# Zeroing unselected attention blocks on VectorE with broadcast limits in place of penalty products on TensorE

## The chip, the cores and the metric

One Trainium2 chip, eight cores, each computing one batch element on its own. The metric is the device time in microseconds of the slowest core. Nothing is exchanged between cores.

## The reference

One decoder layer on x (8, 2048, 1024). One input projection feeds three groups of heads: an mLSTM, a block-sparse causal attention (MoBA) with rotary, and a cross-attention on 256 memory tokens. Their gated outputs go through one output projection (2048 wide to 1024), a residual and a LayerNorm. The change touches the MoBA group (4 heads of 128, blocks of 256 keys). Each query sees its own block causally and, of the blocks fully in the past, the three with the largest gate:

```python
k_mean = jnp.mean(k_blocks, axis=3)
gate = jnp.einsum('bhtd,bhnd->bhtn', qh, k_mean)
gate = jnp.where(fully_past, gate, -jnp.inf)
_, sel = lax.top_k(gate, n_sel)            # n_sel = 3
s_past = jnp.einsum('bhqd,bhqnkd->bhqnk', q_c, k_sel) * scale
p = jax.nn.softmax(jnp.concatenate([s_past, s_own], axis=-1), axis=-1)
```

## The kernel before, in words

A core's 2048 queries are four groups T of 512. All engines walk one list of events, PLAN, made by make_plan; each engine takes the events that concern it, in that order, and waits on semaphores. The function weave mixes a main list and a fill list by their costs: the fill entry is put in as soon as its share of the fill's cost lags behind the main list's.

The first part (until some 385 us) is the mLSTM with most projections. The attention part runs T = 0 to 3. For each T the items are, per head, two memory blocks of 128 keys (kind "m"), and then, per head, two halves of each key block n = 0 to 2T (kind "w", 512 queries wide) and the last key block (kind "n"). Each item has an event "sc" (TensorE: keys by queries into PSUM, line 764 for "w"; ScalarE: exponential into one of four slots E, line 1010) and an event "pv" (TensorE: four products of 129 columns with the values, line 800, which wait for the exponential). "sc" of item i+2 comes before "pv" of item i. At a head's end "on" normalises on VectorE (lines 1269 and 1277) and "ot" transposes on TensorE (line 812).

The fill of T=2 is the gating tiles za 2, zc 3, za 3 (lines 626, 903 and 1136: TensorE, tanh on ScalarE, a product on VectorE) and then the output rows 4 to 7; that of T=3 is the rows 8 to 11. A row i of 128 queries is two halves of four quarters "O" (line 843, four products each); after the fourth, VectorE adds the residual and takes statistics (lines 1306, 1308), "ln1" aggregates, and "ln2", two quarters into the next row, scales the row by lines 1322 and 1327. Rows 12 to 15 follow after T=3. SP loads and stores the rows.

For T = 2 and 3 more than three blocks can be past, and a selection is needed (for T < 2 all past blocks count). "sg" gates (16 tiny products, line 822), "smax" takes maxima of eight (line 1293), "spen" turns them into a penalty of 0 or -30000 for each query and block, "sT" transposes it (line 830) and ScalarE copies it (line 1024) into SELT, 8 blocks by 512 queries per head. In "sc" a second product adds the row of block n to all 128 keys, with a constant esel that picks row n (line 766); for the half of the queries that lie past the own block it is 256 wide (line 770). The exponential then gives zero.

The selection of T=2 is woven into queries(3) and tiles zc 2 ahead of T=2; that of T=3 is spread between the output quarters of rows 4 to 7. SELT was cleared by two memsets on GpSimd at the event "kmb" (lines 1500 and 1501).

Of the kernel before, what the change touches and what calls it, by code (L numbers as in the profile page):

```python
# [13 lines left out]
P = 128  # L14
# [4 lines left out]
LN_EPS = 1e-5  # L19
SC128 = 128.0 ** -0.5  # L20
# [93 lines left out]
def make_plan():  # L114
# [151 lines left out]
    for T in range(4):  # L266
        sel = []
        if T in (1, 2):
            sel = [(0.8, ("sg", T + 1))] + [(0, ("smax", T + 1, k)) for k in range(4)] + [(0, ("spen", T + 1))]
            sel += [(0.3, ("sT", T + 1, h)) for h in range(4)]  # L270
# [26 lines left out]
        main += [(0.3, ("ot", g)) for _, g in dens]  # L297
        fill = []
        if T == 0:
            fill += tiles("za", 1) + tiles("zc", 1) + [(0, ("ldx", 7))]  # L300
        elif T == 1:
            sel2, sel = [({"sg": 2.0, "smax": 1.5, "spen": 5.0, "sT": 1.0}[e[0]], e) for _, e in sel], []
        elif T == 2:
            fill += tiles("za", 2) + tiles("zc", 3) + tiles("za", 3) + [(0, ("ldcat", 2))]
        else:
            fill.append((0, ("ldcat", 3)))
        if T > 0:
            o = []
            for i in range(4 * T - 4, 4 * T):
                o += osl(i)  # L310
            o += [(0, ("ln2", 4 * T - 1))] + ([(0, ("ldcat", T))] if T == 1 else [])
            if sel:
                step = len(o) // (len(sel) + 1)
                o2 = []
                for k in range(len(o)):
                    o2.append(o[k])
                    if k % step == step - 1 and k // step < len(sel):
                        o2.append(sel[k // step])
                o = o2
            fill += o  # L320
# [10 lines left out]
def build_nc(counts):  # L331
# [25 lines left out]
    wob_d = nc.dram_tensor("wob_s", [P, 16, 1024], BF16, kind="Internal").ap()  # L357

# [9 lines left out]
    with ExitStack() as es:  # L368
# [28 lines left out]
        esel = sb("esel", [P, 8, P], BF16)  # L397
# [76 lines left out]
        SELT = [view(84224, [P, 4, 512]), view(154032, [P, 4, 512])]  # L474

# [27 lines left out]
        lnv, lna = sig("lnv"), sig("lna")  # L503
        tanh = sig("tanh")
# [21 lines left out]
        def own_parts(idx):  # L526
# [9 lines left out]
            return [(2 * n + half, 0, (0, 1, 2, 3), False)]  # L536

# [60 lines left out]
        with nc.Block() as block:  # L598
            @block.tensor
            def _(pe):  # L600
# [144 lines left out]
                def scores(idx):  # L745
# [8 lines left out]
                    elif kind == "w":  # L754
# [4 lines left out]
                        selw = n < 2 * T and T >= 2  # L759
                        own = n == 2 * T  # L760
                        if T >= 2:
                            w.wait_ge(*bank.is_free(("sT", T, h)))
                        lo = own_parts(idx)[0][1]
                        mm = pe.matmul(ps[b][:, lo:512], KA[:, h, sl128[kc]], qa[:, h, lo:512], start=True, stop=not (selw or own))  # L764
                        if selw:
                            mm = pe.matmul(ps[b][:], esel[:, n, :], SELT[T % 2][:, h, :], start=False, stop=True)  # L766
                        if own:
                            mm = pe.matmul(ps[b][:, lo:lo + P], ident[:], triA[:], start=False, stop=T < 2)
                            if T >= 2:
                                mm = pe.matmul(ps[b][:, 256:512], esel[:, n, :], SELT[T % 2][:, h, 256:512], start=False, stop=True)  # L770
# [9 lines left out]
                def values(idx):  # L780
# [5 lines left out]
                    w.wait_ge(*bank.is_free(("s", idx)))  # L786
                    w.wait_ge(*pads["va"])
# [96 lines left out]
            def _(act):  # L884
# [136 lines left out]
                def sel_turn(T, h):  # L1021
                    w.wait_ge(*bank.is_full(("sT", T, h)))
                    w.wait_ge(*pads["selt"])
                    act.copy(SELT[T % 2][0:8, h, :], ps[BANK["sT", T, h]][:].bitcast(BF16)[0:8, 0:512]).then_inc(*bank.freed(("sT", T, h)))

# [40 lines left out]
            def _(dve):  # L1066
# [228 lines left out]
                def sel_penalty(T):  # L1295
# [3 lines left out]
                    dve.tensor_scalar(SELB, GSB, -1.0, 30000.0, ALU.add, ALU.mult).then_inc(*gscore.inc("pen", T))  # L1299
# [45 lines left out]
                for ev in PLAN:  # L1345
# [47 lines left out]
            def _(pool):  # L1393
# [72 lines left out]
                for t in (ones32, one1, U32, triT, triA, esel):  # L1466
                    pool.memset(t[:], 1.0).then_inc(*consts.inc("one", t.name))
# [5 lines left out]
                band(esel[:], [[1, 8], [0, P]], 0, ALU.is_equal)  # L1473
# [10 lines left out]
                for ev in PLAN:  # L1484
# [11 lines left out]
                    elif kind == "kmb":  # L1496
                        w.wait_ge(*bank.is_full(("vm", 1, 0)))
                        w.wait_ge(*bank.is_full(("tr", 3, 3)))
                        w.wait_ge(*outm[3, 3, 1])
                        pool.memset(SELT[0], 0.0).then_inc(*pads.inc("selt0"))  # L1500
                        pool.memset(SELT[1], 0.0).then_inc(*pads.inc("selt"))
# [9 lines left out]
            def _(sp):  # L1511
# [36 lines left out]

                def store_row(i):
# [20 lines left out]
                for ev in PLAN:  # L1570
# [15 lines left out]
                    elif kind == "ldcat":  # L1586
                        load_out(*a)
                    elif kind == "ldln":
# [71 lines left out]
```

## Time and profile before

| | before |
|---|---|
| median of three runs | 722.51 us (720.4 to 727.32) |
| profiled execution | 719.3 us |
| its slowest core (6), first to last instruction | 717.8 us |
| its other cores | 707.6 to 717.0 us |
| TensorE busy | 643.5 us (90%) |
| VectorE busy | 427.9 us (60%) |
| ScalarE busy | 356.7 us (50%) |
| GpSimd busy | 163.6 us (23%) |

The span is that of the slowest core; the profiled execution's own time is 1.5 us more. Busy times are sums of instructions on one engine. A product's duration runs from its start to its modelled end and overlaps with the next one, so that its cost on TensorE is read from start to start. The granted clock is given in tenths or as a share of 2.4 GHz.

### The profile page before, as it was taken

How to read it: one execution, taken by the hardware profiler on the slowest of the kernel's cores; microseconds unless marked ns; L12 is line 12 of the kernel's file. 1: busy time of each engine (PE TensorE's matmuls, PEld its weight loads, DVE VectorE, ACT ScalarE, POOL GpSimd, SP SyncE). 2: the span in 40 equal slices, each digit the busy share in tenths (PEclk: the TensorE clock that was granted, in tenths of full speed). 3: DMA queues.
4: the chain of work that ended last, by engine and by line, in shares of the span. 5: the costliest groups of instructions: out<-in, count | busy, mean ns of one | idle time of the engine just before them, and what ended most of it. 6: DMA issues, size and time to landing. Idle time of an engine off the chain costs nothing.

```text
span 717.8 us, 14222 instructions; the slowest of 8 cores (707.6 to 717.8 us)
## 1 busy us (share of the span) xinstructions
PE 643.5 (90%) x4464; PEld 358.8 (50%) x4464; DVE 427.9 (60%) x984; ACT 356.7 (50%) x676; POOL 163.6 (23%) x201
## 2 busy tenths in 40 slices
PE   5989999898999979887979859998899998999895
PEld 5545556454555555543534524554355554555542
DVE  5213667997669567985655517666442554633467
ACT  0366448374768685432565625451565453655510
POOL 8101213374235324673235000022100000000000
PEclk9999999999999999998998979999999998999999
DMA  9954437329975469499454999334301112211132
GB/s 111 151 102 60 60 43 121 58 40 191 138 96 83 119 89 119 60 183 161 68 89 87 275 227 176 101 137 89 59 1 59 60 59 89 89 60 59 60 147 88
DMA packets 46984, 72.94 MB, mean 102 GB/s; under 512 B 6592, under 2 KB 37568, under 8 KB 45760
## 3 DMA queue, kind: packets, MB, share of 16 engines
q0 software_dynamic: 37552, 36.18, 37.4%
q1 hardware_dynamic: 9360, 35.85, 15.5%
q8 instruction: 39, 0.64, 0.3%
q14 instruction: 33, 0.27, 0.1%
HBM read 93.52 MB, written 18.87 MB: 157 GB/s over the span
## 4 chain that ended last, share of the span: by engine, by line
PE 64%; DMA 13%; DVE 11%; issue 5%; ACT 3%; POOL 2%; DVEq 0%; SPq 0%; ACTq 0%; POOLq 0%
PE ps L632 20%; PE ps L843 14%; DMA arena<-w_in 6%; PE ps L626 5%; DMA arena<-catm_s 4%; PE ps L800 4%; PE ps L643 3%; PE ps L764 3%; DMA arena<-w_kv 2%; PE ps L766 2%; PE ps L731 1%; PE ps L719 1%; DVE arena L1277 1%; DVE arena L1116 1%; DVE arena L1115 1%
## 5 line engine op out<-in xcount | busy, mean ns | idle before, releaser
L632 PE MATMUL ps<-arena 128*128 128x512 bf16 x896 | 233.9, 381 | 2.3 <-DVE arena L1195 1.6
L1010 ACT ACTIVATE arena<-ps 128x512 bf16<-128x512 f32 (+1 forms) x176 | 100.7, 578 | 90.1 <-PE ps L766 37.8
L843 PE MATMUL ps<-arena 128*128 128x512 bf16 x512 | 129.8, 387 | 5.2 <-DMA arena<-catm_s 4.0
L632 PEld LDWEIGHTS ps<-arena 128*128 128x128 bf16 x896 | 82.0, 99 | 58.3 <-issue 6.0
L626 PE MATMUL ps<-arena 128*128 128x512 bf16 x384 | 105.1, 386 | 5.0 <-DMA arena<-w_in 2.9
L843 PEld LDWEIGHTS ps<-arena 128*128 128x128 bf16 x512 | 48.7, 99 | 54.8 <-issue 10.4
L1433 POOL TENSOR_TENSOR arena<-arena 128x512 bf16<-128x512 f32 x32 | 40.6, 1269 | 143.9 <-DVE arena L1116 138.7
L800 PEld LDWEIGHTS ps<-arena 128*128 128x128 bf16 x672 | 51.5, 98 | 35.0 <-issue 0.8
L800 PE MATMUL ps<-arena 128*128 128x129 bf16 x672 | 66.4, 221 | 0.0
L1306 DVE SCALAR_TENSOR_TENSOR arena<-arena,ps 128x512 f32<-128x512 f32 x32 | 21.9, 685 | 74.2 <-PE ps L843 74.1
L1205 DVE SCALAR_TENSOR_TENSOR arena<-arena,ps 128x257 f32<-128x257 f32 x120 | 52.4, 479 | 22.0 <-PE ps L719 20.9
L969 ACT CAST arena<-ps 128x512 bf16<-128x512 f32 x64 | 37.1, 586 | 44.5 <-PE ps L697 35.9
L1439 POOL CAST arena<-arena 128x514 bf16<-128x514 f32 x60 | 37.8, 631 | 87.0 <-PE ps L731 78.6
L924 ACT CAST arena<-ps 128x512 bf16<-128x512 f32 (+1 forms) x60 | 34.6, 579 | 34.2 <-PE ps L632 28.2
L1136 DVE SCALAR_TENSOR_TENSOR arena<-arena,ps 128x512 bf16<-128x512 f32 x32 | 21.9, 687 | 49.8 <-ACT arena L903 49.7
L626 PEld LDWEIGHTS ps<-arena 128*128 128x128 bf16 x384 | 34.5, 99 | 32.3 <-issue 8.6
L764 PE MATMUL ps<-arena 128*128 128x512 bf16 (+1 forms) x128 | 47.7, 372 | 0.0
L1446 POOL TENSOR_TENSOR arena<-arena 128x512 bf16<-128x512 f32 x32 | 36.7, 1166 | 30.0 <-DVE arena L1247 29.9
L1397 POOL DMA_DIRECT2D arena<-w_in x23 | 20.9, 909 | 79.2 <-PE ps L632 52.9
L1002 ACT ACTIVATE arena<-arena 128x256 bf16<-128x256 f32 x64 | 33.2, 590 | 9.8 <-DVE arena L1237 6.3
L985 ACT COPY arena<-ps 128x257 f32<-128x257 f32 x64 | 23.8, 372 | 26.2 <-PE ps L731 22.4
L1277 DVE SCALAR_TENSOR_TENSOR arena<-ps,arena 128x128 bf16<-128x128 f32 x128 | 36.0, 344 | 1.1
(160 smaller groups left out, 958.4 us busy)
## 6 DMA issues: line engine op xcount, KB each, us to landing
arena<-w_in POOLq DMA_DIRECT2D x19, 1024.0 KB, 10.9
arena<-x SPq DMA_DIRECT2D x16, 512.0 KB, 3.6
arena<-xT POOLq DMA_DIRECT2D x7, 1024.0 KB, 24.0
y<-arena SPq DMA_DIRECT2D x14, 512.0 KB, 2.7
wob_s<-w_out POOLq DMA_DIRECT2D x8, 512.0 KB, 9.9
catm_s<-arena SPq DMA_DIRECT2D x4, 1024.0 KB, 9.3
arena<-wob_s SPq DMA_DIRECT2D x1, 4096.0 KB, 26.4
arena<-catm_s SPq DMA_DIRECT2D x4, 1024.0 KB, 5.6
```

The costliest lines, as they stand in the source:

```text
L626: mm = pe.matmul(ps[b][:], X[j % 2][:, kc, sl128[c]], WR[sl][:, kc, :], start=kc == 0, stop=kc == 7)
L632: mm = pe.matmul(ps[b][:], WR[sl][:, kc, cs], X[xslot(kind, j)[1]][:, kc, :], start=kc == 0, stop=kc == 7)
L764: mm = pe.matmul(ps[b][:, lo:512], KA[:, h, sl128[kc]], qa[:, h, lo:512], start=True, stop=not (selw or own))
L800: mm = pe.matmul(ps[b][:, o:o + 129], E[:, idx % 4, lo + k * P:lo + (k + 1) * P], v, start=quarter % 2 == 0 and (idx, kc) == first, stop=q ...
L843: mm = pe.matmul(ps[b][:], src, WO[:, kc, half * 512:(half + 1) * 512], start=kc == 0, stop=kc == 15)
L969: act.copy(dst, src).then_inc(*bank.freed(("U", i, u)))
L1010: act.activation(out=E[:, idx % 4, lo:hi], in_=ps[BANK["s", idx]][:, lo:hi], func=AF.Exp, scale=SC128).then_inc(*bank.freed(("s", idx)))
L1205: dve.scalar_tensor_tensor(C32[:, h, dc, 0:257], C32[:, h, dc, 0:257], WX[i // 4 % 2][:, 48 + n:49 + n], ps[BANK["D", i, h, dc]][:, 0:257] ...
L1277: stt = dve.scalar_tensor_tensor(ON[:, g % 2, sl128[quarter]], views[b][:, quarter % 2, 0:128], RD[:, g % 2, quarter:quarter + 1], Z[T][:, ...
L1433: pool.tensor_tensor(dst, RT1, RT2, ALU.add).then_inc(*rot.inc(*key))
L1439: pool.tensor_copy(CBF[:, h, :, 0:257], C32[:, h, :, 0:257]).then_inc(*cbf.inc(i, h))
L1446: pool.tensor_tensor(CATM[j % 2][:, c, :], TG[:, ec, :], CATM[j % 2][:, c, :], ALU.mult).then_inc(*outm.inc(j, h, ec))
```

## The change

The penalty products and esel go. "spen" now makes a limit: the largest bfloat16 for a selected block and 0 for another. "selst" (SP) writes SELT to a DRAM tensor, "mkl" (SP) loads for one head the limits of blocks 0 to 2T, broadcast to all 128 partitions, into one of three former weight slots. VectorE takes the minimum of E and the limits in place, after the exponential; "pv" waits for it. On VectorE this stands at the next item's "sc". For the own key block only queries 256 to 511 are treated. The memsets of SELT go. The selection of T=3 is spread over the gating tiles of T=2, whose order is now za 2, za 3, zc 3.

```diff
             it = items[idx]
+            if it[0] == "w" and T >= 2 and it[3] == 2 * T and it[4] == 1 and 4 * T + it[2] < 13:
+                main.append((0, ("mkl", 4 * T - 8 + it[2] + 3)))
...
-            fill += tiles("za", 2) + tiles("zc", 3) + tiles("za", 3) + [(0, ("ldcat", 2))]
+            fill += tiles("za", 2) + tiles("za", 3) + [(0, ("mkl", 1))] + tiles("zc", 3) + [(0, ("mkl", 2)), (0, ("ldcat", 2))]
...
             if sel:
-                step = len(o) // (len(sel) + 1)
...
+                z, n = fill, len(fill) // len(sel)
+                fill = [x for k in range(len(sel)) for x in z[k * n:(k + 1) * n] + [sel[k]]] + z[len(sel) * n:]
...
+        def mask_of(idx):
+
+            kind, T, h, n, half = ITEMS[idx]
+            if T < 2 or kind != "w":
+                return None
+            return 4 * (T - 2) + h, n, 256 if n == 2 * T else 0
...
-                        if selw:
-                            mm = pe.matmul(ps[b][:], esel[:, n, :], SELT[T % 2][:, h, :], start=False, stop=True)
...
-                            if T >= 2:
-                                mm = pe.matmul(ps[b][:, 256:512], esel[:, n, :], SELT[T % 2][:, h, 256:512], start=False, stop=True)
+                            mm = pe.matmul(ps[b][:, lo:lo + P], ident[:], triA[:], start=False, stop=True)
...
                     w.wait_ge(*bank.is_free(("s", idx)))
+                    if mask_of(idx):
+                        w.wait_ge(*masked[idx])
...
-                    dve.tensor_scalar(SELB, GSB, -1.0, 30000.0, ALU.add, ALU.mult).then_inc(*gscore.inc("pen", T))
+                    dve.tensor_scalar(SELB, GSB, BF16_MAX, None, ALU.mult).then_inc(*gscore.inc("pen", T))
+
+                def mask(idx):
+                    m, n, lo = mask_of(idx)
+                    e = E[:, idx % 4, lo:512]
+                    w.wait_ge(*d_mk[m % 3][m])
+                    w.wait_ge(*bank.is_free(("s", idx)))
+                    dve.tensor_tensor(e, e, MASK[m % 3][:, n, lo:512], ALU.min).then_inc(*masked.inc(idx))
...
+                    elif kind == "sc" and a[0] and mask_of(a[0] - 1):
+                        mask(a[0] - 1)
...
-                        pool.memset(SELT[0], 0.0).then_inc(*pads.inc("selt0"))
-                        pool.memset(SELT[1], 0.0).then_inc(*pads.inc("selt"))
...
+                def spill_selection(T):
+                    for h in range(4):
+                        w.wait_ge(*bank.is_free(("sT", T, h)))
+                    sp.dma_start(out=sel_d[T - 2].rearrange("h (n t) -> n h t", n=8), in_=SELT[T % 2][0:8, :, :]).then_inc(*d_sel.inc(T))
+
+                def load_mask(m):
+                    T, h = 2 + m // 4, m % 4
+                    w.wait_ge(*d_sel[T])
+                    if m == 0:
+                        w.wait_ge(*bank.is_full(("qc", 3, 3)))
+                    elif m == 1:
+                        w.wait_ge(*bank.is_full(("za", 3, 3)))
+                    elif m == 2:
+                        w.wait_ge(*bank.is_full(("zc", 3, 3)))
+                    else:
+                        w.wait_ge(*masked[max(k for k in range(len(ITEMS)) if mask_of(k) and mask_of(k)[0] == m - 3)])
+                    n = (2 * T + 1) * 512
+                    sp.dma_start(out=MASK[m % 3].rearrange("p n t -> p (n t)")[:, 0:n], in_=sel_d[T - 2, h:h + 1, 0:n].partition_broadcast(P)).then_inc(*d_mk[m % 3].inc(m))
```

## Rows read from the trace of the kernel before

**Rows 1.** The head of the page.

```profile
span 717.8 us, 14222 instructions; the slowest of 8 cores (707.6 to 717.8 us)
```

**Rows 2.** Stretches, core 6: busy us (count) of PE, PEld, DVE, ACT, POOL; clock; DMA.

```profile
520.00:600.00 80.00, 78.36 (x568) 43.18 (x567) 35.64 (x93) 41.62 (x77) 0.00 (x0) 1.00 0.15 54
608.00:678.00 70.00, 69.00 (x542) 40.47 (x541) 27.52 (x65) 42.56 (x79) 0.00 (x0) 0.99 0.20 72
```

**Rows 3.** Timeline in T=3: start us, us, engine, line, operation, [idle before].

```profile
623.14 0.38 PE L764 MATMUL ps<-arena 128*128 128x512 bf16 x1
...
623.41 0.69 DVE L1306 SCALAR_TENSOR_TENSOR arena<-arena,ps 128x512 f32<-128x512 f32 x1 [4.82 <-PE ps L843]
623.57 0.39 PE L800 MATMUL ps<-arena 128*128 128x129 bf16 x4
623.79 0.38 PE L764 MATMUL ps<-arena 128*128 128x512 bf16 x1
623.88 1.26 ACT L1010 ACTIVATE arena<-ps 128x512 bf16<-128x512 f32 x2 [0.92 <-PE ps L766]
...
624.20 0.69 DVE L1308 BATCH_NORM_STATS2 arena<-arena 128x6 f32<-128x512 f32 x1
...
624.45 1.03 PE L843 MATMUL ps<-arena 128*128 128x512 bf16 x4
...
625.31 1.29 DVE L1322 SCALAR_TENSOR_TENSOR arena<-arena 128x1024 f32<-128x1024 f32 x1
625.32 0.38 PE L764 MATMUL ps<-arena 128*128 128x512 bf16 x1
...
626.77 1.28 DVE L1327 SCALAR_TENSOR_TENSOR arena<-arena 128x1024 f32<-128x1024 f32 x1 [0.17 <-DVE arena L1322]
```

**Rows 4.** The penalty products' line, and a score product in T=2's timeline.

```profile
L766 PE MATMUL ps<-arena,esel x80: 379/379/379, 527.2 to 674.7; 128*128 128x512 bf16 x80
...
528.53 0.38 PE L764 MATMUL ps<-arena 128*128 128x512 bf16 x1
```

**Rows 5.** Groups of VectorE by form: busy us, mean ns, idle before.

```profile
L1343 DVE TENSOR_TENSOR arena<-ident,convw_s 128x512 bf16<-128x512 bf16 x8 | 4.9, 685 | 0.5 <-POOL ident L1461 0.5
...
L1079 DVE CAST arena<-arena 128x512 f32<-128x512 int32 x4 | 1.7, 419 | 0.0
```

**Rows 6.** Timeline: two handovers between engines, with a normalising step.

```profile
523.27 0.60 ACT L903 ACTIVATE arena<-ps 128x512 f32<-128x512 f32 x1 [0.56 <-PE ps L626]
...
523.98 0.69 DVE L1136 SCALAR_TENSOR_TENSOR arena<-arena,ps 128x512 bf16<-128x512 f32 x1 [1.88 <-ACT arena L903]
...
601.64 0.22 DVE L1269 RECIPROCAL arena<-ps 128x2 f32<-128x2 f32 x2
601.91 1.13 DVE L1277 SCALAR_TENSOR_TENSOR arena<-ps,arena 128x128 bf16<-128x128 f32 x4
...
603.18 0.59 PE L812 MATMUL ps<-ident,arena 128*128 128x128 bf16 x4 [2.89 <-DVE arena L1277]
```

**Rows 7.** DMA issues (KB each, median us to landing); the last selection copy.

```profile
arena<-x SPq DMA_DIRECT2D x16, 512.0 KB, 3.6
...
arena<-ln_g SPq DMA_DIRECT2D x1, 512.0 KB, 8.5
...
512.62 0.57 ACT L1024 COPY arena<-ps 8x512 bf16<-8x512 bf16 x1 [0.52 <-PE ps L830]
```

**Rows 8.** GpSimd's memset; a stretch as in rows 2; the wait for catm_s.

```profile
386.66 1.80 POOL L1500 MEMSET arena<- 128x2048 bf16 x1
...
388.00:392.00 4.00, 3.04 (x24) 1.59 (x22) 1.96 (x7) 2.32 (x5) 3.10 (x3) 1.00 0.95 241
...
423.69 1.86 PE L843 MATMUL ps<-arena 128*128 128x512 bf16 x4 [4.02 <-DMA arena<-catm_s]
```

**Rows 9.** Stretches of core 6 behind the end of T=2, as in rows 2.

```profile
604.00:606.00 2.00, 1.60 (x5) 0.58 (x5) 1.50 (x2) 1.38 (x4) 0.00 (x0) 0.50 0.00 0
606.00:610.00 4.00, 4.00 (x20) 1.83 (x18) 0.47 (x3) 1.68 (x3) 0.00 (x0) 0.59 0.33 131
```

More of the change, by code:

```diff
@@ L19 @@
 LN_EPS = 1e-5
+BF16_MAX = 255.0 * 2.0 ** 120
 SC128 = 128.0 ** -0.5
@@ L269, in make_plan @@
             sel = [(0.8, ("sg", T + 1))] + [(0, ("smax", T + 1, k)) for k in range(4)] + [(0, ("spen", T + 1))]
-            sel += [(0.3, ("sT", T + 1, h)) for h in range(4)]
+            sel += [(0.3, ("sT", T + 1, h)) for h in range(4)] + [(0, ("selst", T + 1))]
         if T == 0:
@@ L301, in make_plan @@
         elif T == 1:
-            sel2, sel = [({"sg": 2.0, "smax": 1.5, "spen": 5.0, "sT": 1.0}[e[0]], e) for _, e in sel], []
+            sel2, sel = [({"sg": 2.0, "smax": 1.5, "spen": 5.0, "sT": 1.0, "selst": 0.0}[e[0]], e) for _, e in sel] + [(0.0, ("mkl", 0))], []
         elif T == 2:
-            fill += tiles("za", 2) + tiles("zc", 3) + tiles("za", 3) + [(0, ("ldcat", 2))]
+            fill += tiles("za", 2) + tiles("za", 3) + [(0, ("mkl", 1))] + tiles("zc", 3) + [(0, ("mkl", 2)), (0, ("ldcat", 2))]
         else:
@@ L312, in make_plan @@
             if sel:
-                step = len(o) // (len(sel) + 1)
[L314 to L319, printed above, removed]
+                z, n = fill, len(fill) // len(sel)
+                fill = [x for k in range(len(sel)) for x in z[k * n:(k + 1) * n] + [sel[k]]] + z[len(sel) * n:]
             fill += o
@@ L396, in build_nc @@
         triA = sb("triA", [P, P], BF16)
-        esel = sb("esel", [P, 8, P], BF16)
         one1 = sb("one1", [P, 1], F32)
@@ L474, in build_nc @@
         SELT = [view(84224, [P, 4, 512]), view(154032, [P, 4, 512])]
+        MASK = [WR[k] for k in range(3)]
         def sig(name, step=1):
@@ L503, in build_nc @@
         lnv, lna = sig("lnv"), sig("lna")
+        d_sel, d_mk = sig("d_sel", 16), [sig("d_mk%d" % k, 16) for k in range(3)]
+        masked = sig("masked")
         tanh = sig("tanh")
@@ L758, in scores @@
                         w.wait_ge(*consts["last"])
-                        selw = n < 2 * T and T >= 2
                         own = n == 2 * T
-                        if T >= 2:
-                            w.wait_ge(*bank.is_free(("sT", T, h)))
                         lo = own_parts(idx)[0][1]
-                        mm = pe.matmul(ps[b][:, lo:512], KA[:, h, sl128[kc]], qa[:, h, lo:512], start=True, stop=not (selw or own))
-                        if selw:
-                            mm = pe.matmul(ps[b][:], esel[:, n, :], SELT[T % 2][:, h, :], start=False, stop=True)
+                        mm = pe.matmul(ps[b][:, lo:512], KA[:, h, sl128[kc]], qa[:, h, lo:512], start=True, stop=not own)
                         if own:
-                            mm = pe.matmul(ps[b][:, lo:lo + P], ident[:], triA[:], start=False, stop=T < 2)
-                            if T >= 2:
-                                mm = pe.matmul(ps[b][:, 256:512], esel[:, n, :], SELT[T % 2][:, h, 256:512], start=False, stop=True)
+                            mm = pe.matmul(ps[b][:, lo:lo + P], ident[:], triA[:], start=False, stop=True)
                     else:
@@ L1022, in sel_turn @@
                     w.wait_ge(*bank.is_full(("sT", T, h)))
-                    w.wait_ge(*pads["selt"])
+                    if T == 3:
+                        w.wait_ge(*outm[3, 3, 1])
                     act.copy(SELT[T % 2][0:8, h, :], ps[BANK["sT", T, h]][:].bitcast(BF16)[0:8, 0:512]).then_inc(*bank.freed(("sT", T, h)))
@@ L1465, in _ @@
                 load_weights(2)
-                for t in (ones32, one1, U32, triT, triA, esel):
+                for t in (ones32, one1, U32, triT, triA):
                     pool.memset(t[:], 1.0).then_inc(*consts.inc("one", t.name))
@@ L1587, in _ @@
                         load_out(*a)
+                    elif kind == "selst":
+                        spill_selection(*a)
+                    elif kind == "mkl":
+                        load_mask(*a)
                     elif kind == "ldln":
```

6 lines of the change are left out of this document (1 added, 5 removed).

## The prediction, made before the changed kernel was run

> **What bounds the kernel now.** The page's head gives the span, 717.8 us on the slowest core, 707.6 on the fastest [rows 1]. Busy shares over all of it say nothing of a stage, so I read the stretches of core 6 in which the penalty products run. From 520 to 600 us (query group T=2) TensorE is busy 78.4 of 80 us, from 608 to 678 us (T=3) 69.0 of 70 us, while VectorE has 35.6 and 27.5 us of work and ScalarE about 42 in each [rows 2]. TensorE sets the time there, so what is taken off it counts, if nothing behind it becomes late. Then the timeline of a piece of T=3 shows the order of work [rows 3]. One attention block is a score product, a penalty product and four value products: the scores start at 623.14, the values at 623.57, the next block at 623.79. From start to start that is 0.43 us for two wide products, 0.215 each, and 0.22 for the four value products. A quarter of an output row is 0.87 us (624.45 to 625.32), and comes about every second block in T=3. In T=2 each block has about 0.86 us of other products: scores at 527.0 (0.215 before the first penalty product) and 528.53 are 1.52 us apart [rows 4].
>
> **What is removed.** 80 penalty products of 512 columns [rows 4] and, on the query blocks' own keys, 16 of 256. The row's 379 ns is latency of pipelined products; their worth is the spacing, 0.215 us, and half of it, 0.107 (an estimate), for the narrow ones: 80 x 0.215 + 16 x 0.107 = 18.9 us. T=2 has 32 and 8 of them (7.7 us), T=3 48 and 8 (11.2 us). All of it is on the path, as TensorE never idles there.
>
> **What is added on VectorE.** 80 minima of 512 columns and 16 of 256, between ScalarE's exponential and the value products. Before has no such instruction. The bounds are 0.685 us (the 2-byte two-input product of line 1343) and 0.419 us (the copy of line 1079) [rows 5]. Line 1343 has the operation and type, but reads each convolution weight 128 times over; line 1079 reads and writes contiguous 4-byte elements in SBUF. The minimum's operands are contiguous in SBUF too and half as wide, so it is nearest to line 1079: I take 0.42. That makes about 16 us in T=2 and 23 in T=3; VectorE's sum (52 of some 80, 51 of some 70) stays under TensorE's, so load alone does not bound.
> The row at 685 ns would make the sum below 735. The Trainium skill (Vector Engine (DVE) Microarchitecture Reference, 5.1) has two-source operations on 2-byte operands at two elements a cycle, but at one where one element is read repeatedly; VectorE: DVE Perf Modes gives such a 512-column operation, as an estimate, (256+151)/0.96 = 424 ns, by which the sum stays at 723.5. Line 1343's 685 ns agrees with the exception; no row here shows the fast case.
>
> **The chain and its slack.** From the start of a block's scores: exponential starts after 0.53 us (623.35 to 623.88) and takes 0.60 [rows 3]; ScalarE to VectorE 0.11 (523.27+0.60 to 523.98), VectorE to TensorE 0.14 (601.91+1.13 to 603.18) [rows 6]. With the minimum: 0.53+0.60+0.11+0.42+0.14 = 1.80 us. The plan issues the values of block i after the scores of block i+2. After the change a block costs TensorE 0.435 us, so in T=3, with one output quarter between, the values are due 2 x 0.435 + 0.865 + 0.215 = 1.95 us after the scores. Slack 0.15 us for the first block of a pair; the second waits for ScalarE (exponentials 0.63 apart, scores 0.435 apart) and misses by 0.05, about 24 times: 1.2 us. In T=2 the values are due 2.8 to 3.7 us after the scores, slack 1.0 to 1.9 us.
>
> **What delays the minima.** VectorE runs in plan order, and the minimum of block i stands at the scores of block i+1, behind any output, row or normalising step put before them; TensorE's values wait for it. I walked the plan's order of T=3, three patterns:
> Outputs. Lines 1306 and 1308 start 0.28 us after the quarter's last product (623.13 to 623.41) and take 1.48 [rows 3]; the minimum is done and seen 0.28+1.48+0.42+0.14 = 2.32 us after it. Where the quarter falls just before the next scores (rows 8.1, 9.0, 10.1), values are due after 0.22+0.22+0.215 = 0.65: 1.67 lost each, 5.0. Where another quarter lies between (9.1, 10.0, 11.0) they are due after 1.73: 0.6 each, 1.8. Two outputs (8.0, 11.1) have no minimum behind them.
> Row scaling. Lines 1322 and 1327 hold VectorE 2.74 us (625.31 to 628.05) [rows 3]. Starting as the previous minimum ends (1.66), they let the next be seen 1.66+2.74+0.56 = 4.96 us after the earlier block's scores; the values of rows 8 and 9 are due at 2.38 and 3.68, losing 2.6 and 1.3; row 10, just behind a normalising step, 1.9. Together 5.8.
> Normalising. Two reciprocals and four products, 1.4 us (601.64 to 603.04) [rows 6], four times with minima behind: 0.4 each, 1.6.
> T=3: 1.2+5.0+1.8+5.8+1.6 = 15.4 us lost against 11.2 gained.
> In T=2 the slack covers an output (2.32 against 2.6 or more). Row scaling exceeds it by 0.8, three times; one output without a quarter behind it 0.6; four gating tiles, whose product on VectorE waits for ScalarE's tanh, 0.25 each: 4.0 against 7.7.
>
> **What moves and the DMAs.** The selection of T=3 (16 tiny products, 16 maxima, four transposes, four copies of 0.56 us on ScalarE) goes from between T=2's output quarters to its gating tiles. Work is the same; its maxima leave the output quarters, its copies join tanh on ScalarE, where the slack above takes them. I cost it at nothing; without that slack, the four copies would be 2.2 us. On SP come two spills (32 KB) and eight broadcasts (640 or 896 KB). Transfers of this size land in 3.6 us (512 KB) to 8.5 us (the broadcast of 512 KB, on a loaded queue) [rows 7], so 4.5 to 11 us for 640 KB. The first is needed some 13 us after the last selection copy (513 us [rows 7], first T=2 penalty product 527.2 [rows 4]); the second, released by the last gating tile of its slot, some 7.6 us later (five blocks of 1.3 us and the exponential); the others are issued two heads (13 us or more) ahead. Nothing, or 3 us at the slow rate. SP's row stores stand behind these waits, but a row buffer is reused a whole row later, so I charge nothing; one row late would cost about one output, 1.5 us.
> Two memsets of 1.80 us on GpSimd vanish ahead of an xT transfer [rows 8]. Its queue is then saturated until catm_s lands, for which TensorE waits 4.02 us. The DMA engines are 95% busy from 388 to 392 us, so up to 3.5 us earlier issue can bring it 0 to 1.5 us forward: I take 1. The memset and select of the constant esel lie at the start of GpSimd, beside VectorE's set-up: nothing.
>
> **The sum.** -18.9 (products) + 15.4 (T=3) + 4.0 (T=2) - 1.0 (memsets) = -0.5. Waits of up to 2.6 us also risk TensorE's clock: TensorE idled before 603.18 us for 2.89 [rows 6], and at 604 to 606 us the granted clock is 0.50 (1.2 GHz), at 606 to 610 us 0.59 [rows 9]: 2 x 0.50 + 4 x 0.41 = 2.6 us of work lost. I add half a drop and a little, 1.5 us: +1.0. The profiled execution took 719.3 us (span 717.8), the median of the three is 722.5, so the forecast is 722.5 + 1.0 = 723.5 us.
>
> **Rivals.** (a) The waits are half what I walked, since VectorE's long steps fall in its idle gaps: 723.5 - 9.7 = 713.8; with none, 704. For it: VectorE had idled 4.8 us before the output at 623.41 [rows 3]. Against: plan order fixes who stands behind whom. 0.22.
> (b) The minimum takes 0.685, 0.27 more. The second of a pair's minima is then seen 0.53+0.60+0.11+2x0.685+0.14 = 2.75 us after the pair's first scores, with its values due at 0.435+1.95 = 2.39: 0.37 late, 24 times, 8.9 in place of 1.2; 0.27 at some 12 long steps is 3.2; T=2 1. Together +12, 735.5. This is the slower case; it decides from about 0.56 us, half-way between the bounds, where +6 takes it past 1%. 0.15.
> (c) The clock falls in three of the long waits: three drops of 2.6 us, +8: 731.5. For it: the drop above; against: the waits are mostly shorter than that 2.89 us. The Trainium skill (TensorE: Matmul & The Clock Gate, Part 1) says that the gate opens by activity and closes in idleness; this trace agrees, with the 0.50 above. 0.13.
> (d) A broadcast is late in T=2: +3, 726.5. 0.08.
> Forecast itself 0.42, its own range 717 to 730.
>
> **Chances and range.** Within 1% of before (about what a measurement can tell) is 715.3 to 729.7. Slower: (b), (c) and the forecast's upper edge, 0.33. Faster: most of (a), 0.22. The rest 0.45. The range 711 to 737 reaches half-way into (a) and takes in (b); about 0.2 is outside.
>
> **What would show it.** Minima at 0.42 or 0.69 us; TensorE idle before value products, released by VectorE, some 14 us in T=3 and 4 in T=2; those waits behind lines of outputs and row scaling; T=3 longer and T=2 shorter than before; catm_s waited for 3 us. I am wrong if T=3 has few such idles, or if value products wait for DMA.

## The result and the profile after

| | before | after |
|---|---|---|
| median of 20 runs each | 724.99 us | 728.31 us |
| profiled execution | 719.3 us | 728.9 us |
| slowest core | 717.8 us (core 6) | 727.3 us (core 2) |
| TensorE busy | 643.5 us | 633.9 us |
| VectorE busy | 427.9 us | 459.4 us |

The changed kernel takes 1.0041 times as long as before (95% interval 1.0022 to 1.006): 3.0 us more. The medians are of all 20 runs; the ratio leaves out those in which one die was slowed at a lower clock. The forecast was 723.5 us within 711 to 737, a change of +1.0 us, and within 1%. A second measurement of the same two kernels, the baseline of the experiments, gave 1.0036 (1.0011 to 1.006).

The head and the busy line of the page after, beside [rows 1]:

```profile
span 727.3 us, 14345 instructions; the slowest of 8 cores (715.6 to 727.3 us)
...
PE 633.9 (87%) x4368; PEld 349.8 (48%) x4368; DVE 459.4 (63%) x1080; ACT 353.8 (49%) x676; POOL 158.7 (22%) x197
```

The stretches of [rows 2], core 2 after:

```profile
520.00:600.00 80.00, 72.32 (x510) 38.19 (x509) 46.02 (x130) 42.92 (x81) 0.00 (x0) 0.98 0.32 104
608.00:678.00 70.00, 58.27 (x447) 32.93 (x448) 46.83 (x121) 38.30 (x76) 0.00 (x0) 0.95 0.23 87
```

TensorE was busy 78.4 and 69.0 us in these stretches of core 6; on core 2 it is now busy 72.3 and 58.3. It has less to do and waits instead. The sums of TensorE's waits from 360 us on say for whom (line waited at, engine and line waited for, us in total, times, longest). Core 2 after:

```profile
PE ps L815 <- DVE arena L1281: 18.2, 12, 3.0
PE ps L803 <- DVE arena L1310: 12.7, 11, 2.9
PE ps L846 <- DMA arena<-catm_s: 6.7, 1, 6.7
PE ps L634 <- DMA arena<-w_in: 5.3, 2, 3.0
```

Core 2 before had 19.1 us in 14 waits in the first of these (lines 812 and 1277 there), nothing in the second, and no wait for catm_s. So two things are new: the value products (line 803) wait for the minimum (line 1310), 12.7 us on every core; and all eight cores now wait for catm_s, 2.7 to 6.7 us, where before only core 6 did [rows 8]. The waits for the weights w_in are not read: over the eight cores they sum to 19.3 us before, 29.4 after and 19.4 in the repeat of the changed kernel.

To place the time I split each core's execution at the first memory score of every T, and take the median of the eight cores (us; T=1 includes the first gating tiles and the selection of T=2). In every trace two cores lack some 13 to 16 of the 512 records of output products; there the first product of row 12 was found by its distance from the last value product.

| kernel | first part | T=1 | T=2 | T=3 | rows 12 to 15 |
|---|---|---|---|---|---|
| before | 384.5 | 88.3 | 90.5 | 78.1 | 37.2 |
| after | 388.4 | 94.0 | 89.8 | 78.3 | 37.2 |
| after, again | 384.2 | 93.4 | 90.3 | 78.1 | 37.2 |
| without penalty products | 386.3 | 88.4 | 84.9 | 68.2 | 36.7 |
| after, without minima | 383.9 | 92.4 | 83.6 | 68.7 | 36.8 |
| after, memsets back | 384.9 | 88.3 | 89.2 | 77.9 | 37.1 |
| before, memsets behind | 387.1 | 92.5 | 94.1 | 78.7 | 36.8 |
| after, xT held back (x6_late) | 387.6 | 91.1 | 90.2 | 78.0 | 37.4 |
| after, lag 3 | 386.3 | 92.8 | 88.3 | 76.0 | 37.1 |
| after, lag 3 and memsets | 383.5 | 88.2 | 87.1 | 75.7 | 37.1 |
| before, selection moved | 387.0 | 89.1 | 90.7 | 78.7 | 36.8 |

T=0 is 33.2 to 33.4 us in each. The first part varies by some 4 us between executions of one kernel (388.4 and 384.2), so differences there are not read. In T=2 and T=3, where the change was made, almost nothing changed (T=2 0.7 and 0.2 us less, T=3 0.2 and 0.0 more). The loss is in T=1, 5 us, long before the first minimum.

### The profile page after: what moved, and what is told of

The parts are those of the page before. It is cut to its first block, busy times and chain, and to the rows that moved or that the text cites. A ratio compares the mean times of both kernels' runs of the same rounds, so it can differ in the third digit from the quotient of the medians.

```text
span 727.3 us, 14345 instructions; the slowest of 8 cores (715.6 to 727.3 us)
## 1 busy us (share of the span) xinstructions
PE 633.9 (87%) x4368; PEld 349.8 (48%) x4368; DVE 459.4 (63%) x1080; ACT 353.8 (49%) x676; POOL 158.7 (22%) x197
## 4 chain that ended last, share of the span: by engine, by line
PE 59%; DMA 15%; DVE 12%; issue 7%; ACT 4%; POOL 2%; DVEq 1%; ACTq 0%; SPq 0%; POOLq 0%
PE ps L640 20%; PE ps L846 13%; DMA arena<-w_in 9%; PE ps L634 5%; DMA arena<-catm_s 4%; PE ps L803 4%; PE ps L651 3%; PE ps L769 3%; PE ps L739 1%; DVE arena L1251 1%; PE ps L727 1%; DVE arena L1317 1%; DVE km L1259 1%; DVE arena L1120 1%; DVE arena L1119 1%
## 5 line engine op out<-in xcount | busy, mean ns | idle before, releaser
L640 PE MATMUL ps<-arena 128*128 128x512 bf16 x896 | 237.1, 386 | 8.3 <-DMA arena<-w_in 6.5
L1013 ACT ACTIVATE arena<-ps 128x512 bf16<-128x512 f32 (+1 forms) x176 | 98.4, 578 | 92.7 <-PE ps L769 46.6
L846 PE MATMUL ps<-arena 128*128 128x512 bf16 x512 | 132.3, 392 | 7.9 <-DMA arena<-catm_s 6.7
L634 PE MATMUL ps<-arena 128*128 128x512 bf16 x384 | 105.9, 387 | 7.4 <-DMA arena<-w_in 5.3
L803 PE MATMUL ps<-arena 128*128 128x129 bf16 x672 | 66.4, 220 | 13.3 <-DVE arena L1310 12.7
L972 ACT CAST arena<-ps 128x512 bf16<-128x512 f32 x64 | 37.1, 587 | 39.1 <-PE ps L705 30.9
L1310 DVE TENSOR_TENSOR arena<-arena 128x512 bf16<-128x512 bf16 (+1 forms) x96 | 36.1, 394 | 22.9 <-ACT arena L1013 22.0
L1317 DVE SCALAR_TENSOR_TENSOR arena<-arena,ps 128x512 f32<-128x512 f32 x32 | 21.9, 685 | 37.4 <-PE ps L846 37.2
L1459 POOL TENSOR_TENSOR arena<-arena 128x512 bf16<-128x512 f32 x32 | 36.7, 1164 | 30.7 <-DVE arena L1251 30.6
L988 ACT COPY arena<-ps 128x257 f32<-128x257 f32 x64 | 23.7, 371 | 33.4 <-PE ps L739 27.9
L1005 ACT ACTIVATE arena<-arena 128x256 bf16<-128x256 f32 x64 | 33.2, 590 | 9.6 <-DVE arena L1241 6.3
```

What stands on the lines that cost most here:

```text
L634: mm = pe.matmul(ps[b][:], X[j % 2][:, kc, sl128[c]], WR[sl][:, kc, :], start=kc == 0, stop=kc == 7)
L640: mm = pe.matmul(ps[b][:], WR[sl][:, kc, cs], X[xslot(kind, j)[1]][:, kc, :], start=kc == 0, stop=kc == 7)
L803: mm = pe.matmul(ps[b][:, o:o + 129], E[:, idx % 4, lo + k * P:lo + (k + 1) * P], v, start=quarter % 2 == 0 and (idx, kc) == first, stop=q ...
L846: mm = pe.matmul(ps[b][:], src, WO[:, kc, half * 512:(half + 1) * 512], start=kc == 0, stop=kc == 15)
L972: act.copy(dst, src).then_inc(*bank.freed(("U", i, u)))
L1013: act.activation(out=E[:, idx % 4, lo:hi], in_=ps[BANK["s", idx]][:, lo:hi], func=AF.Exp, scale=SC128).then_inc(*bank.freed(("s", idx)))
```

## The experiments

Ratios are to the kernel before on the same chip, with 95% intervals.

| kernel | median us | before, us | ratio |
|---|---|---|---|
| after_again | 725.20 | 722.21 | 1.0036 (1.0011 to 1.0060) |
| memset_back | 721.80 | 722.21 | 0.9980 (0.9955 to 1.0006) |
| slow_min | 734.45 | 722.21 | 1.0171 (1.0142 to 1.0201) |
| lag3 | 718.92 | 722.21 | 0.9962 (0.9942 to 0.9981) |
| x6_late | 723.55 | 724.66 | 0.9989 (0.9962 to 1.0016) |
| no_penalty | 706.26 | 724.66 | 0.9761 (0.9720 to 0.9803) |
| lag3_x6_late | 715.18 | 724.66 | 0.9894 (0.9858 to 0.9930) |
| sel_moved | 721.70 | 724.66 | 0.9967 (0.9941 to 0.9993) |
| lag3_memset | 712.58 | 721.47 | 0.9883 (0.9850 to 0.9916) |
| lag3_split | 712.65 | 721.47 | 0.9872 (0.9841 to 0.9903) |
| memset_behind | 724.36 | 721.47 | 1.0049 (1.0023 to 1.0075) |
| no_minima | 706.77 | 721.47 | 0.9808 (0.9768 to 0.9848) |

### The baseline again

The changed kernel as it is.

> The changed kernel as it is, beside the kernel before on the same chip. If the loss of 0.4% is the attention stages' (waits on VectorE's minima eat the 18.9 us of products), groups T=2 and T=3 are together within 3 us of before and nothing else moves. If it is elsewhere, the part from the start of T=1 to the start of T=2 is longer than before on the same chip, by some 3 us or more, and T=2 with T=3 is 1 to 3 us shorter.

It came out at 1.0036, as in the result. All eight cores waited for catm_s again (2.6 to 5.6 us), and the minima's waits were again 12.7 us in 11.

### The memsets: put back, and moved behind in the kernel before

memset_back is the changed kernel with the two memsets on GpSimd where they were:

```diff
+                    elif kind == "kmb":
...
+                        w.wait_ge(*outm[3, 3, 1])
+                        pool.memset(SELT[0], 0.0).then_inc(*pads.inc("selt0"))
+                        pool.memset(SELT[1], 0.0).then_inc(*pads.inc("selt"))
```

> The changed kernel with the two GpSimd memsets of the selection tiles put back ahead of the xT transfer. The theory that was on record (an earlier xT transfer brings the load of catm_s forward) expects 1 us more than the changed kernel. The rival (the xT transfer, issued 3.5 us earlier, now competes with the weight load and catm_s and makes TensorE wait longer for catm_s) expects 1.5 to 3 us less than the changed kernel, and a wait for catm_s as long as before, about 4 us. If the memsets do nothing, it is as long as the changed kernel within 0.2%.

0.9980 against 1.0036: two memsets that compute nothing of use make the kernel 0.56%, 4.0 us, faster, more than the 1.5 to 3 us expected of the rival. T=1 is back at 88.3 us, and the waits for catm_s shrink to 0.7 to 2.1 us on three cores.

The order of the transfers shows why (SP's and GpSimd's timelines, core 2). Before:

```profile
387.43 0.32 SPq L1533 DMA_DIRECT2D catm_s<-arena  x1
...
387.47 1.80 POOL L1500 MEMSET arena<- 128x2048 bf16 x1
...
390.97 0.94 POOL L1397 DMA_DIRECT2D arena<-xT  x1
...
392.02 0.81 SPq L1577 DMA_DIRECT2D arena<-wob_s  x1
```

After:

```profile
391.52 0.94 POOL L1410 DMA_DIRECT2D arena<-xT  x1
...
391.65 0.32 SPq L1539 DMA_DIRECT2D catm_s<-arena  x1
...
397.98 0.33 SPq L1602 DMA_DIRECT2D arena<-wob_s  x1
398.36 0.85 SPq L1553 DMA_DIRECT2D arena<-catm_s  x1
```

SP may issue the wob_s load (4 MB) and the catm_s load (1 MB), which TensorE waits for, only when the catm_s store has landed. Between the store and the wob_s load, SP's queue also takes four loads of 512 KB: ln_g, ln_b and two rows of x. Before, xT came 3.54 us after that store was issued, held back by the memsets; after, 0.13 us ahead of it. The load of catm_s, once issued, takes longer to land: 25.7 to 30.2 us before (the longest on core 6, the one that waited), 29.4 to 32.8 after, 25.2 to 28.4 with the memsets back. Whether the store too lands later is not clear: from its issue to the issue of the wob_s load the median of the eight cores is 5.0 us before and 5.1 with the memsets back, 5.9 after, but 5.3 in the repeat of the changed kernel. Stretches of core 2 as in [rows 2], before:

```profile
396.00:400.00 4.00, 3.29 (x32) 2.19 (x32) 2.60 (x10) 2.16 (x4) 0.00 (x0) 1.00 1.15 347
400.00:404.00 4.00, 3.95 (x39) 2.62 (x38) 2.24 (x9) 3.19 (x6) 0.88 (x1) 1.00 1.15 335
```

After:

```profile
396.00:400.00 4.00, 2.56 (x20) 1.39 (x20) 2.09 (x9) 2.30 (x5) 0.00 (x0) 1.00 1.00 114
400.00:404.00 4.00, 3.36 (x33) 2.26 (x34) 2.59 (x9) 2.16 (x4) 0.00 (x0) 1.00 0.92 144
```

The DMA engines are nearly as busy (1.00 and 0.92 against 1.15), but move 114 and 144 GB/s in place of 347 and 335. The trace's record of single packets shows what fills them. xT moves in packets of 1 KB, the four loads of 512 KB in packets of 4 KB, catm_s in 8 KB and wob_s in 32 KB, and while both queues have work, they go about one for one (after, core 2, 404 to 408 us: 242 packets of xT, 244 of SP's). In the 12 us from the issue of the wob_s load, SP's queue moved 3.0 to 4.0 MB on seven cores before and 2.2 MB on core 6; after, 1.4 to 2.6 MB; with the memsets back, 2.4 to 4.0 MB. The Trainium skill (DMA: Bandwidth & Descriptors, Queues, rings and completion order) has each DMA engine go round its queues packet by packet; 242 against 244 agrees.

It is not the wob_s load itself that is slowed. From its first packet of 32 KB to the end of its last it takes 16.7 us before, 16.9 after and 16.2 with the memsets back (medians of the cores). But its first packet comes 10.7 us after the issue of the store before, 16.4 after, 15.0 in the repeat and 12.0 with the memsets back. Until then 129 packets of xT have gone before, 545 after, 685 in the repeat and 140 with the memsets back. So an earlier xT takes packet slots from the loads of 4 KB packets that stand ahead of wob_s in SP's queue, and wob_s and catm_s start later. Against packets of 32 KB the same one for one costs little (20 packets of 1 KB in 2 us).

memset_behind tries this on the kernel before: its memsets stay, but run after the issue of that xT transfer.

```diff
                         load_x(*a)
+                        if a[0] == 6:
+                            pool.memset(SELT[0], 0.0).then_inc(*pads.inc("selt0"))
+                            pool.memset(SELT[1], 0.0).then_inc(*pads.inc("selt"))
...
-                        pool.memset(SELT[0], 0.0).then_inc(*pads.inc("selt0"))
-                        pool.memset(SELT[1], 0.0).then_inc(*pads.inc("selt"))
```

> The kernel before with its two memsets behind the issue of the xT transfer in place of ahead of it; no other change. If the issue time of that transfer is the cause of the longer stretch from T=1 to T=2, this alone makes the kernel before 3 to 5 us slower, 1.004 to 1.007, with a wait for catm_s on most cores. If the loss needs something else of the change, it is the same as before.

xT is now issued 0.53 us after the store in place of 3.54. 1.0049: 3.5 us slower, with nothing else changed. All eight cores now wait for catm_s, 2.1 to 6.6 us, its load takes 29.0 to 33.0 us to land, and SP's queue moves 1.5 to 2.4 MB in those 12 us. Core 4's row of the waits:

```profile
PE ps L843 <- DMA arena<-catm_s: 6.6, 1, 6.6
```

The first packet of wob_s comes 15.8 us after the store, behind 605 packets of xT. So the memsets act through the time at which xT is issued, and the rest of the change has no part in it. T=1 is 92.5 us here against 88.3. T=2 is longer too in this execution, 94.1 against 90.5 us, and waits there for the weights w_in 1.9 to 5.0 us, against 1.9 to 2.8 before; the rest of that is open.

### The transfer of xT held back much further

x6_late lets the changed kernel's xT transfer wait until catm_s is loaded:

```diff
+                    if n == 6:
+                        w.wait_ge(*d_catl[0][0])
```

> The changed kernel, still without the memsets, but GpSimd issues the xT transfer only once catm_s has landed. The theory that the memsets did nothing but hold that transfer back behind the weight load expects the wait for catm_s to be gone on all cores, the stretch from T=1 to T=2 at 88 to 89 us in place of 93, and 4 to 5 us less than the changed kernel (ratio to before about 0.997). If the memsets acted in another way (on VectorE or on the clock), the time stays that of the changed kernel.

0.9989: 3.4 us faster than the changed kernel, less than with the memsets and less than the 4 to 5 us expected; T=1 is 91.1 us, not 88 to 89. No core waits for catm_s any more, but on five cores a value product waits instead (0.4 to 5.9 us) for the residual of an output row. Core 5, waits:

```profile
PE ps L634 <- DMA arena<-w_in: 6.3, 2, 5.0
PE ps L803 <- DVE arena L1317: 5.9, 1, 5.9
```

On core 5 VectorE's residual (line 1317) had itself idled 8.5 us for a row of x, which SP issued at 447.8 us and which was used at 456.95: xT and the weights behind it, now issued from 420 us on, keep the DMA engines full meanwhile (busy share 1.09 to 1.17 from 440 to 452 us). The wait for catm_s has moved in part to another load on SP's queue.

### The price of the minimum

slow_min has the same minimum in another form of instruction:

```diff
-                    dve.tensor_tensor(e, e, MASK[m % 3][:, n, lo:512], ALU.min).then_inc(*masked.inc(idx))
+                    dve.scalar_tensor_tensor(e, e, 1.0, MASK[m % 3][:, n, lo:512], ALU.mult, ALU.min).then_inc(*masked.inc(idx))
```

> The changed kernel with each minimum as a scalar_tensor_tensor, whose rows with this many elements run at 0.685 us in place of 0.417. My walk of the plan prices it at +11 us against the changed kernel: 9 in the pairs of T=3, 3 at the long steps, 1 in T=2 less what was late already. If VectorE has gaps enough to take the minima, it is within 3 us of the changed kernel.

VectorE's groups by form (busy us, mean ns, idle before), after:

```profile
L1310 DVE TENSOR_TENSOR arena<-arena 128x512 bf16<-128x512 bf16 x80 | 32.0, 417 | 18.6 <-ACT arena L1013 18.0
...
L1310 DVE TENSOR_TENSOR arena<-arena 128x256 bf16<-128x256 bf16 x16 | 4.4, 283 | 4.2 <-ACT arena L1013 4.0
```

slow_min:

```profile
L1310 DVE SCALAR_TENSOR_TENSOR arena<-arena 128x512 bf16<-128x512 bf16 x80 | 52.4, 683 | 12.9 <-ACT arena L1013 12.8
```

0.27 us more for each minimum costs 1.0171 - 1.0036 = 0.0135, or 9.8 us; the expectation had said 11, rival (b) 12 with the same 0.27. TensorE's direct waits for minima rise from 12.7 us in 11 to 19.4 in 22 on core 2. VectorE has room in both stretches (46.0 us of 80 and 46.8 of 70 after), so its load alone does not explain the waits; lag3, below, changes only the order and keeps the load. The Trainium skill (Vector Engine (DVE) Microarchitecture Reference, 5.1) counts two-tensor operations on 2-byte elements among those that do two elements a cycle; 417 ns, against 683 ns for the scalar form, agrees.

### The two sides taken apart

no_penalty is the kernel before without its penalty products; no_minima is the changed kernel without its minima, with selection, spills and broadcasts kept.

```diff
-                        if selw:
-                            mm = pe.matmul(ps[b][:], esel[:, n, :], SELT[T % 2][:, h, :], start=False, stop=True)
```

> The kernel before without the 96 penalty products and with nothing in their place: unselected past blocks are not zeroed, so that part of the computation is left out. My price of the products, 18.9 us, is the whole that the change could take: T=2 shorter by 7.7 and T=3 by 11.2 us. If TensorE was not the limit all along there, less comes out, 10 to 15 us.

```diff
-                    if mask_of(idx):
-                        w.wait_ge(*masked[idx])
...
-                    elif kind == "sc" and a[0] and mask_of(a[0] - 1):
-                        mask(a[0] - 1)
```

> The changed kernel with its selection, spills and broadcasts but without the minima: unselected past blocks are not zeroed, so that part is left out. Against no_penalty (0.9761 of before) it has the broadcasts, the moved selection and the early xT transfer (about +0.0056). If the broadcasts cost nothing, T=2 and T=3 are those of no_penalty within 1 us (84.9 and 68.9) and the ratio is 0.979 to 0.983. If SP's waits or the 6 MB of transfers cost time, T=3 is 2 us or more longer.

The products were worth 0.0239 x 724.66 = 17.3 us. The minima cost (1.0036 - 0.9808) x 722 = 16.5 us, give or take 3.4. The two kernels that have neither take 84.9 and 83.6 us in T=2, 68.2 and 68.7 us in T=3 (68.2, not 68.9 as the expectation has it, with all eight cores in the median), so spills and broadcasts show no cost there. The DMA issues after (KB each, median us to landing) answer the guess of 4.5 to 11 us:

```profile
arena<-sel_s SPq DMA_DIRECT2D x4, 896.0 KB, 6.2
arena<-sel_s SPq DMA_DIRECT2D x4, 640.0 KB, 4.2
```

In T=1 no_minima has 92.4 us, against 94.0 and 93.4 for the changed kernel: that loss has next to nothing to do with the minima.

### Scores one block further ahead

lag3 issues a value product three scores behind, for T of 2 and 3:

```diff
-        main += [(0.4, ("sc", idx)), (0.4, ("sc", idx + 1))]
+        lag = 3 if T >= 2 else 2
+        main += [(0.4, ("sc", idx + k)) for k in range(lag)]
...
-            if idx + 2 < end:
-                main.append((0.4, ("sc", idx + 2)))
+            if idx + lag < end:
+                main.append((0.4, ("sc", idx + lag)))
```

> The changed kernel with three scores ahead of the values in T=2 and T=3 in place of two. My theory (the loss is the time by which a minimum comes too late for values due two blocks later) expects TensorE's idle time in front of the values to fall from some 12 us to under 4, and 5 to 9 us less than the changed kernel. The rival (VectorE and ScalarE as a whole are what bounds T=3) expects no more than 2 us of gain, as a longer lead cannot mend a rate.

0.9962 against 1.0036: 5.3 us less. Against the repeat of the changed kernel T=2 is 2.0 us shorter and T=3 2.1. Waits of lag3's slowest core:

```profile
PE ps L816 <- DVE arena L1282: 23.1, 17, 3.0
...
PE ps L804 <- DVE arena L1311: 2.1, 3, 1.2
```

The waits for minima fell by 10.6 us (12.7 to 2.1), but those of a head's transposes for the normalising step rose by 4.9 (18.2 to 23.1). Net 5.7, close to the 5.3 measured. With the same work on VectorE and ScalarE the waits for minima fall to 2.1 us, so it is not the rate of these engines that costs them, but how late the minimum comes. Probably the last scores of a head, now earlier, are missing at its end, where they covered the normalising; that was not tried by itself.

lag3_x6_late has both edits:

> The changed kernel with three scores ahead of the values and with the late xT transfer: both causes mended. If they add, as different stretches should, it is 5.3 + 4 = 9 to 10 us faster than the changed kernel, ratio to before 0.990 to 0.992. If the clock or the DMA work takes some of it back, 0.994 or more.

0.9894: it is 0.0068 below lag3, as x6_late is 0.0047 below the changed kernel; the two gains add, within the intervals. lag3_memset joins lag3 and the memsets instead:

> The changed kernel with three scores ahead of the values and with the two memsets put back ahead of the xT transfer. Both causes are mended, in different stretches: lag3 alone gave 0.9962 and memset_back 0.998 where the changed kernel is at 1.0036, so the sum is 1.0036 - 0.0074 - 0.0056 = 0.9906 of before, 0.988 to 0.993, with T=1 at 88.3 us (89.5 with the late xT transfer).

0.9883, 8.4 us below the kernel before, which is clearly less than both kernels take. Nothing waits for catm_s. The kernel before with scores three ahead was not run; it has no wait of value products that a longer lead could remove, but that is argued, not shown.

lag3_split is lag3_memset with the second row-scaling operation (line 1338 after) of rows 4 to 6 and 8 to 10 put behind the next minimum:

```diff
                     dve.scalar_tensor_tensor(xr, xr, MV4[:, k, 0:1], LNG, ALU.subtract, ALU.mult).then_inc(*lnv.inc("g", i))
+                    late.append(i)
+                    if not (4 <= i <= 6 or 8 <= i <= 10):
+                        row_finish(late.pop())
...
                         mask(a[0] - 1)
+                        if late:
+                            row_finish(late.pop())
```

> As lag3_memset, but in rows 4 to 6 and 8 to 10 the second step of the row scaling (1.28 us) runs after the next minimum in place of before it. If what is left of the waits is row scaling in front of a minimum, the 2.1 us that lag3 still waits for minima are gone and it is 1 to 2 us faster than lag3_memset. If the rest is the wait for normalising at the heads' ends, nothing changes, within 0.2%.

Waits of its slowest core:

```profile
PE ps L816 <- DVE arena L1282: 24.1, 17, 3.0
...
PE ps L804 <- DVE arena L1311: 1.1, 2, 0.8
```

The minima's waits lose 1.0 us, the normalising waits gain 1.0. The times, 712.65 and 712.58, can't be told apart.

### The moved selection alone

sel_moved is the kernel before with the selection of T=3 spread over the gating tiles of T=2 in place of the output quarters.

```diff
-                step = len(o) // (len(sel) + 1)
...
+                z, n = fill, len(fill) // len(sel)
+                fill = [x for k in range(len(sel)) for x in z[k * n:(k + 1) * n] + [sel[k]]] + z[len(sel) * n:]
```

> The kernel before with the one change that the selection of T=3 stands between the gating tiles of T=2 in place of between its output quarters. I costed the move at nothing: within 0.2% of before, T=2 within 1 us. If the four copies on ScalarE beside tanh find no slack, or if the maxima between output quarters had cost something, 1 to 2 us more or less, all of it in T=2.

0.9967 (0.9941 to 0.9993): the move alone gains some 2.4 us, a little more than the 0.2% expected, and the interval nearly reaches 1. The profiled execution shows it nowhere: T=1 is 89.1 us and 88.3 before, T=2 90.7 and 90.5, T=3 78.7 and 78.1.

## Which steps of the prediction held, and which failed

The time came inside the range, within 1% of before as forecast, but in part by luck: four terms missed by 1.6 to 5.0 us and partly cancelled. Of the signs named, the minimum's 0.42 us and TensorE's waits behind outputs and row scaling came, though 8.8 us in T=3 where some 14 were named; catm_s was waited for 2.7 to 6.7 us, not 3. T=3 was to be 4.2 us longer and T=2 3.7 us shorter; neither moved by more than 0.7.

**Products removed: -18.9 us forecast, -17.3 (14.3 to 20.3) measured.** In no_penalty, T=2 is 5.6 us shorter (7.7 forecast) and T=3 9.9 (11.2). The spacing from start to start gave nearly the right price, but "TensorE never idles there" was a misreading: the kernel before waits 4.5 us in T=2 and 3.4 in T=3 for the normalising step (core 0). Without the products these waits are 5.4 and 4.5 us, so 2.0 us of what was removed came back as waiting.

**The minimum at 0.42 us: 0.417 measured**, and 0.283 for the narrow ones. The contiguous copy of [rows 5] was the right neighbour; rival (b) falls. Which of the differences from line 1343 decides, the weight read 128 times over or another, no run separates.

**T=3's waits: 15.4 us forecast, 9.4 measured** (78.1, repeated, against 68.7 us). This term of the sum was mis-sized. The direct waits, 8.8 us, show by how much, one by one; timeline of T=3, core 2 after:

```profile
631.04 0.39 PE L803 MATMUL ps<-arena 128*128 128x129 bf16 x4 [1.41 <-DVE arena L1310]
...
638.90 0.33 PE L803 MATMUL ps<-arena 128*128 128x129 bf16 x3 [1.89 <-DVE arena L1310]
...
642.17 0.39 PE L803 MATMUL ps<-arena 128*128 128x129 bf16 x4 [1.47 <-DVE arena L1310]
```

Four more follow, of 0.32, 0.89, 1.35 and 1.42 us, at 651.32, 656.76, 668.15 and 676.92. What VectorE did ahead of each sorts them. Ahead of the second it scaled a row:

```profile
635.82 1.28 DVE L1333 SCALAR_TENSOR_TENSOR arena<-arena 128x1024 f32<-128x1024 f32 x1
...
637.27 1.28 DVE L1338 SCALAR_TENSOR_TENSOR arena<-arena 128x1024 f32<-128x1024 f32 x1 [0.17 <-DVE arena L1333]
```

Outputs right before scores: 1.41, 1.47 and 1.35, where I had three of 1.67 (4.2 against 5.0). Outputs with a quarter between: 0.32 once, where I had 0.6 three times. Row scaling: 1.89, 0.89 and 1.42, where I had 2.6, 1.3 and 1.9 (4.2 against 5.8). The 1.2 us for the second of a pair and the 1.6 us for normalising did not come at all; the waits for the normalising itself even went from 19.1 to 18.2 us. I had added each delay as if the engines were otherwise abreast. My reading is that a wait puts TensorE back against ScalarE and VectorE, so that the next is smaller; no run takes that apart.

**T=2's waits: 4.0 us forecast, 6.7 measured** (90.3, repeated, against 83.6 us). The direct waits are 3.9 us, near the forecast, but 2.9 of them are one wait that I had not seen. Timeline, core 2 after:

```profile
575.71 1.28 DVE L1333 SCALAR_TENSOR_TENSOR arena<-arena 128x1024 f32<-128x1024 f32 x1
...
577.16 1.28 DVE L1338 SCALAR_TENSOR_TENSOR arena<-arena 128x1024 f32<-128x1024 f32 x1 [0.17 <-DVE arena L1333]
577.55 0.60 ACT L1013 ACTIVATE arena<-ps 128x512 bf16<-128x512 f32 x1 [0.74 <-PE ps L769]
578.36 0.68 DVE L1317 SCALAR_TENSOR_TENSOR arena<-arena,ps 128x512 f32<-128x512 f32 x1
...
579.14 0.69 DVE L1319 BATCH_NORM_STATS2 arena<-arena 128x6 f32<-128x512 f32 x1
579.76 1.07 DVE L1310 TENSOR_TENSOR arena<-arena 128x512 bf16<-128x512 bf16 x3
...
580.31 0.39 PE L803 MATMUL ps<-arena 128*128 128x129 bf16 x4 [2.90 <-DVE arena L1310]
```

Row scaling and an output stand back to back, 4.1 us of VectorE (575.71 to 579.83), ahead of three minima. I had walked each pattern of T=2 by itself, and never one behind the other.

**Waits in sum: 19.4 us forecast, 16.5 measured.** Of the 16.5, 11.6 are direct (12.7 for minima, less 1.1 that the normalising waits have less than the 19.3 us of no_minima). Some 1.9 are the clock: over 510 to 600 and 600 to 685 us the granted clock is on average 0.965 and 0.961 on the eight cores of the repeated changed kernel, and 0.969 and 0.979 without minima, so 0.004 x 90 + 0.018 x 85. The 1.5 us put into the forecast for this was the right size. The other 3 us I can't place.

**Memsets removed: -1.0 us forecast, +4.0 measured.** This step failed in its sign. I took 3.5 us of earlier issue as up to 1.5 us gained, since the DMA engines are saturated until catm_s lands. But the transfer that comes earlier is not the one waited for: it takes packet slots from the loads that stand ahead of wob_s and catm_s on the other queue. memset_back and memset_behind show it from both sides, 4.0 and 3.5 us.

**The selection moved, at nothing: -2.4 us measured** by itself, with an interval from 0.5 to 4.3 us; its place stays open.

**Broadcasts at nothing:** held, with no wait for them; rival (d) falls. Rival (c), three clock drops for 8 us, falls too, with 1.9 us. Rival (a), waits half as long, had the direction but not the size: 16.5 us is 85% of 19.4.

The measured parts, -17.3, +16.5, +4.0 and -2.4, sum to +0.8 us, against +2.6 to +3.3 measured. Each is known within 2 to 3.5 us, so this closes, but only so far. That the sum came near is luck as much as insight, as the errors of the forecast partly cancelled: waits 2.9 us too high, products 1.6 too large, memsets 5.0 too low.

## What to carry to other kernels

Where work moves from the engine that bounds to one with room, the gain here was set by how far ahead the bounding engine's order was written, not by the other's load: the same change gave +0.36% with scores two blocks ahead, -0.38% with three, and -1.17% with three and the memsets kept. An instruction that goes ahead of a DMA issue sets the time of that transfer, so look at what it will share the engines with, above all when its packets are small and small packets stand ahead of an awaited load on the other queue. Removing a wait at one place of an in-order queue may hand part of it on; compare all waits of the engine, not that one.

## What the runs showed of the hardware

- A minimum of two 2-byte operands, 512 wide, takes 417 ns as a two-tensor instruction and 683 ns as a scalar-and-two-tensor one with a factor of 1.0.
- Broadcasts of 640 and 896 KB landed in 4.2 and 6.2 us, 152 and 145 KB per us, as the plain load of 512 KB in 3.6 us [rows 7] does (142); I had allowed 11 us.
- Queues that shared the DMA engines were served about packet by packet: 133 packets of 1 KB against 132 of SP's from 406 to 408 us, 20 against 20 (of 32 KB) from 414 to 416. Engines busy at 1.00 moved 114 GB/s with 280 packets of 1 KB and 52 of SP's (core 2 after, 396 to 400 us); at 1.15 they moved 347 GB/s with 155 and 282 (core 2 before, same stretch). In the two opposite experiments one DMA issued 3.0 to 3.7 us earlier cost 3.5 and 4.0 us.
- A wait costs more than its length. Core 2 after waits 6.73 us for catm_s, until 430.97. The stretches:

```profile
424.00:428.00 4.00, 0.25 (x2) 0.00 (x0) 0.00 (x0) 1.08 (x2) 0.00 (x0) 0.60 0.92 284
428.00:432.00 4.00, 1.03 (x3) 0.44 (x4) 0.00 (x0) 0.00 (x0) 0.00 (x0) 0.50 1.11 175
432.00:436.00 4.00, 4.00 (x13) 1.46 (x12) 0.00 (x0) 1.15 (x2) 0.00 (x0) 0.62 1.13 166
```

The granted clock is 0.60, 0.50 (1.2 GHz) and, with TensorE at work again, still 0.62 of 2.4 GHz. The 2.90 us wait in T=2 had such a drop behind it on core 5, where a quarter then took 1.91 us, and none on core 2 (1.00 from 580 to 584 us):

```profile
578.75 1.91 PE L846 MATMUL ps<-arena 128*128 128x512 bf16 x4
```
